# An expert's outputs turned two per step in its follower's first three steps, and its scatter-add issued in three parts

**Trace summary.** How to read it: one execution, slowest core, us unless ns; L and a number is a source line. 1 busy time by engine, 2 the same in 40 slices (tenths; PEclk the granted TensorE clock), 3 DMA queues, 4 the chain that set the end, 5 groups by cost and what they waited for, 6 DMA issues and landing times. The chain is left out here.

```text
span 3626.1 us, 63437 instructions
## 1 busy us (share of the span) xinstructions
PE 3187.4 (88%) x24739; PEld 3108.8 (86%) x24739; DVE 1708.3 (47%) x3202; ACT 1371.3 (38%) x2323; POOL 746.6 (21%) x485
## 2 busy tenths in 40 slices
PE   5999999789939999629999999999999999999970
PEld 5999999689937888629999999999999999999970
DVE  6100000367844665445555554555455554555436
ACT  6211111378833433204434344334344444444422
POOL 1555200244402222200010101011101101110016
PEclk9999999899979999759999999999999999999995
DMA  3334222466543333125656556655655565656635
GB/s 112 124 128 139 87 70 64 123 135 134 120 154 107 125 115 119 61 81 147 192 179 193 150 179 192 181 166 179 197 176 169 175 188 175 189 163 185 187 88 203
DMA packets 491122, 530.51 MB, mean 146 GB/s; under 512 B 77137, under 2 KB 454881, under 8 KB 486929
## 3 DMA queue, kind: packets, MB, share of 16 engines
q1 hardware_dynamic: 407264, 432.49, 39.0%
q0 software_dynamic: 81328, 86.25, 9.2%
q10 hardware_dynamic: 2304, 8.39, 0.6%
HBM read 440.06 MB, written 86.66 MB: 145 GB/s over the span
## 5 line engine op out<-in xcount | busy, mean ns | idle before, releaser
L100 PE MATMUL moe_sums<-moe_x_hi,moe_w_lo 128*128 128x258 f32 x3072 | 894.9, 291 | 56.4 <-DVE moe_x_lo L2110 43.0
L102 PE MATMUL moe_sums<-moe_x_hi,moe_w_hi 128*128 128x258 f32 x3072 | 882.8, 287 | 0.0
L101 PE MATMUL moe_sums<-moe_x_lo,moe_w_hi 128*128 128x258 f32 x3072 | 882.7, 287 | 0.0
L2094 DVE TENSOR_TENSOR moe_w_lo<-moe_stage,moe_w_hi 128x2048 fp32r<-128x2048 f32 (+1 forms) x320 | 653.2, 2075 | 369.4 <-ACT moe_w_hi L2037 361.7
L100 PEld LDWEIGHTS moe_sums<-moe_x_hi,moe_w_lo 128*128 128x128 f32 x3072 | 597.9, 195 | 59.4 <-issue 57.2
L2037 ACT ACTIVATE moe_w_hi<-moe_stage 128x2048 fp32r<-128x2048 f32 (+1 forms) x320 | 543.2, 1733 | 170.1 <-DMA moe_stage<-in_w_e_gate 76.5
L101 PEld LDWEIGHTS moe_sums<-moe_x_lo,moe_w_hi 128*128 128x128 f32 x3072 | 600.0, 195 | 0.0
L102 PEld LDWEIGHTS moe_sums<-moe_x_hi,moe_w_hi 128*128 128x128 f32 x3072 | 595.6, 194 | 0.0
L100 PE MATMUL moe_sums<-moe_h_hi,moe_w_lo 128*128 128x258 f32 x1536 | 444.3, 289 | 15.4 <-DVE moe_w_lo L2094 13.9
L102 PE MATMUL moe_sums<-moe_h_hi,moe_w_hi 128*128 128x258 f32 x1536 | 434.7, 283 | 0.0
L101 PE MATMUL moe_sums<-moe_h_lo,moe_w_hi 128*128 128x258 f32 x1536 | 434.2, 283 | 0.0
(11 more groups left out here) (219 smaller groups left out, 5666.6 us busy)
## 6 DMA issues: line engine op xcount, KB each, us to landing
moe_stage<-in_w_e_gate SPq DMA_DIRECT2D x96, 1024.0 KB, 7.4
moe_stage<-in_w_e_up SPq DMA_DIRECT2D x96, 1024.0 KB, 7.6
moe_stage<-in_w_e_down SPq DMA_DIRECT2D x128, 768.0 KB, 5.2
u_t<-inp_u_out SPq DMA_DIRECT2D x26, 1032.0 KB, 5.0
mrg_gate<-u_t SPq DMA_DIRECT2D x56, 256.0 KB, 3.2
inp_w_stage<-in_w_in SPq DMA_DIRECT2D x26, 512.0 KB, 6.1
mid_early_fold<-in_seq_dft POOLq DMA_DIRECT2D x24, 350.4 KB, 5.5
inp_x_in<-in_x SPq DMA_DIRECT2D x16, 512.0 KB, 3.6
```

The lines of the kernel that those rows point to most:

```text
L100: pe.matmul(out, w_lo, x_hi, start=first, stop=False)
L101: pe.matmul(out, w_hi, x_lo, start=False, stop=False)
L102: return pe.matmul(out, w_hi, x_hi, start=False, stop=last)
L2094: dve.tensor_tensor(w_lo[:, s, :w], stage[:, s, :w], w_hi[:, s, :w].bitcast(F32), ALU.subtract).then_inc(w_lo_made, 1)
```

**Old kernel.**

| what | us |
|---|---|
| median of 3 runs | 3632.92 (3624.05 to 3640.22) |
| the profiled execution: its own time | 3627.86 |
| its span | 3626.1 |
| TensorE busy | 3187.4 (88%) |
| VectorE busy | 1708.3 (47%) |
| ScalarE busy | 1371.3 (38%) |
| GpSimd busy | 746.6 (21%) |
| scatter-adds on GpSimd, 48 of them | 131.5, mean 2.739 each, median 8.9 from issue to landing |
| gathers on GpSimd, 48 of them | 101.2, mean 2.109 each, median 11.9 from issue to landing |
| ScalarE waiting for a gate block's load, 1740 to 3540 us | 71.5 in 14 waits |
| ScalarE waiting for a down block's load, same stretch | 65.6 in 15 waits |

**Computes.**

```python
def expert_choice_moe(h, w_router, w_gate, w_up, w_down):
    B, L, _ = h.shape                       # L = 2064 tokens of 1024 features
    cap = CAPACITY_FACTOR * L // N_EXPERTS  # 258
    aff = jax.nn.softmax(jnp.einsum('bld,de->ble', h, w_router).astype(jnp.float32), axis=-1)
    g, idx = lax.top_k(jnp.swapaxes(aff, 1, 2), cap)
    bidx = jnp.arange(B)[:, None, None]
    xg = h[bidx, idx]
    a = jnp.einsum('becd,edf->becf', xg, w_gate)
    b = jnp.einsum('becd,edf->becf', xg, w_up)
    y = jnp.einsum('becf,efd->becd', jax.nn.silu(a) * b, w_down)
    y = y * g[..., None].astype(y.dtype)
    return jnp.zeros_like(h).at[bidx, idx].add(y)
```

**Change tried.** TensorE turns two output pieces in each of the follower's first three gate/up steps and none in the other three; VectorE scales them in the same steps. GpSimd waits for the two halves of one group of rows, then issues that group's scatter-add; each of the three has its own wait and its own tick (a small instruction that orders the queue). The semaphores of the attention stage are cleared and freed at its end, with a barrier of all engines.

```diff
@@ attention_and_fourier @@
                         probs_high(*head_at(n - TURN_LAG))
+        m.clear_semaphores()
@@ experts, tensor @@
                         gate_and_up(e, step // 2, step % 2)
                         if earlier:
-                            turn_y(e - 1, step)
+                            for v in range(2 * S)[2 * step:2 * step + 2]:
+                                turn_y(e - 1, v)
@@ experts, vector @@
                             if earlier:
-                                output(e - 1, step)
+                                for v in range(2 * S)[2 * step:2 * step + 2]:
+                                    output(e - 1, v)
@@ experts, gpsimd @@
-                def scatter(e, n):
-                    pool.wait_ge(y_scaled, 2 * S * (e + 1))
+                def scatter(e, s, n):
+
+                    pool.wait_ge(y_scaled, 2 * S * e + 2 * s + 2)
                     pool.wait_ge(token_out_set, e + 1)
-                    if not (isinstance(e, int) and e == 0):
+                    if s == 0 and not (isinstance(e, int) and e == 0):
 
                         pool.wait_ge(scattered, 16 * S * e)
                     tick(n)
-                    for s in range(S):
-                        pool.indirect_dma_start(dram["total"], bass.IndirectOffsetOnAxis(ap=token_out[:, s:s + 1], axis=0),
-                                                y_rows[:, s, :], None, compute_op=ALU.add).then_inc(scattered, 16)
+                    pool.indirect_dma_start(dram["total"], bass.IndirectOffsetOnAxis(ap=token_out[:, s:s + 1], axis=0),
+                                            y_rows[:, s, :], None, compute_op=ALU.add).then_inc(scattered, 16)
 
                 def body(e, earlier, following):
+                    n = 4 * e - 2 if earlier else 1
                     if following:
-                        gather(e + 1, 2 * e if earlier else 1)
+                        gather(e + 1, n)
+                        n = n + 1
                     if earlier:
-                        scatter(e - 1, 2 * e + 1 if following else 2 * e)
+                        for s in range(S):
+                            scatter(e - 1, s, n + s)
...
-                scatter(N_EXPERTS - 1, 2 * N_EXPERTS - 1)
+                for s in range(S):
+                    scatter(N_EXPERTS - 1, s, 4 * N_EXPERTS - 3 + s)
```

**After the run.** Run time went down by 1.6%.

The kernel after took 3571.57 us (median of 4 runs, 3567.81 to 3573.40), the kernel before 3629.94 us beside it (median of 4, 3624.05 to 3640.22). The ratio is 0.9838, with a 95% interval from 0.9818 to 0.9858: faster by 58 us, or 1.6%. The two profiled executions have spans of 3626.1 and 3568.6 us, 57.5 us apart.

A forecast was written before the change was run, and what follows sets the result against it. TensorE, busy almost throughout the expert stage, was taken to set the time. From 3632.9 us, less 32 at the seams and 2.5 at the end, plus 2 for clearing semaphores: about 3600 us, range 3562 to 3636 us.

The forecast's parts named there:

- The main cause: At expert seams: scatter-adds share DMA engines with last down and next gate blocks; moving them some 40 us forward wins 32 us.
- The chain from the scatter-adds to a late gate block to TensorE's wait: At a seam: scatter-adds make the gate load late, ScalarE's rounding waits 5.22 us, x_lo stands behind it; 42.1 us in 11 waits.
- The waits at the seams (between two experts) and their clock, 42 and 22 us: At expert seams: vanished waits win 42 us, clock 2 us at each of 11; 64 us in all, about half expected.
- The half that was kept back: Of the seams' 64 us only 32 expected: loads may stay late otherwise, and gather plus scatters delay some gate/up blocks.
- The gather and the scatter-adds together would delay gate/up blocks, the way to 3675 us: Gate/up steps: TensorE stalls 3 us in each of 15 experts, seams keep theirs; chance of slower by over 0.5%: 0.08.
- The stage's end, 3 us less half a microsecond for two more ticks: At the expert stage's end: first scatter needs two outputs instead of six, 3 us won, half lost to ticks; 2.5 us.
- The clearing of semaphores after attention, 2 us lost: After the attention stage: the added clearing of semaphores costs about 2 us.

**Why the prediction was right.**

The forecast was 3600 us, a gain of 32.5 us; measured were 3571.57 us, a gain of 58 us. The direction held, the mechanism held in its main line, and the time lies in the range. The size of the gain was forecast at little more than half, and the terms below say where.

**The main cause.** An expert's three scatter-adds (its outputs, added to the total by GpSimd's transfers) no longer run beside the last down blocks and the next expert's first gate block. A kernel like the one after, but with these transfers held until the sixth gate/up step of the following expert, took 3641.25 us against 3630.8 before; the kernel after takes 3571.57. Without any scatter-add the kernel before took 3551.29 us. So their place in time is worth the whole of the measured 58 us.

**The chain from the scatter-adds to a late gate block to TensorE's wait.** Its outline held: the 71.5 us that ScalarE waited for gate blocks fell to nothing, and with them TensorE's 42.1 us of waits on x_lo, the low part of the next expert's input rows. But the gate block is not the only way. With the scatter-adds put back behind the sixth step, ScalarE waited 84.6 us for down blocks and 41.3 for gate blocks, and TensorE 50.5 us for low parts of weights and 2.1 for x_lo. With the turning of before and the scatter-adds in three parts, the gate blocks cost ScalarE only 7.2 us and the kernel still took 3617.24 us. The prediction named the last down blocks as sharing the DMA engines, but priced the wait on x_lo alone.

**The waits at the seams (between two experts) and their clock, 42 and 22 us, were put at 64 us, of which half was forecast.** The size was off. It was 58 us in the expert stage: it ran from the first scaled output piece at 1762.9 us to the last at 3520.1 us before, and from 1767.8 to 3466.8 us after, which is 1757.2 against 1699.0 us. The half that was kept back, for loads late for other reasons and new delays in the gate/up steps, was a guess and did not have to be: after the change ScalarE waits for loads 11.5 us in all. The two parts were, however, not of the sizes given. The idle time fell by 30.4 us and not by 42.1, because 13 waits of about 3.1 us come out from under the old ones. The same 13 show when the scatter-adds are left out altogether (41.1 us). The waits on the weights' low parts, 13.9 us in 9, which the sum left out, went too. The clock gave 27.1 us and not 22: the same 24739 multiplications took 3160.3 us instead of 3187.4. That the full 64 us come so near to the 58 is partly luck, as the terms are off in both directions; and the 5 us of clock are no more than executions of one kernel differ by (0.939 to 0.943 in the four without scatter-adds, where 0.001 is about 3.4 us).

**The gather and the scatter-adds together would delay gate/up blocks, the way to 3675 us.** Such delays did not reach TensorE: the median landing time of a gate block between 2000 and 3300 us fell from 7.4 to 5.1 us. That of a down block rose from 5.2 to 11.8 us, since those are the blocks that are now loaded meanwhile, but they are issued two steps ahead, and ScalarE waited at most 1.7 us for one.

**The stage's end, 3 us less half a microsecond for two more ticks.** It was 3.3 us: 32.2 us from the last six pieces to the final norm before, 28.9 us after. No run shows the half microsecond: from the first to the last issue of the last three scatter-adds are 5.5 us before and 5.6 us after.

**The clearing of semaphores after attention, 2 us lost.** No run shows this term, and it can't be told apart. The first scaled output piece started 4.9 us later in the kernel after, but in kernels without the clearing it started at 1769.6 us (no scatter-adds), 1760.5 us (80 rows) and 1771.3 us (plain scatter), against 1762.9 us before. The start of the stage moves by more than the clearing could cost from one profiled execution to another.

**Which part of the change does it.** Two pieces per step alone, with the scatter-adds in one block, gave 3578.32 us. Three parts alone gave 3617.24 us. There the parts issued after the fourth and sixth step still meet the down blocks (69.4 us of ScalarE's waits). The early turning has nearly all of the gain; the parts add some 7 us by the medians, 3 of them at the end, with intervals that overlap.

**What to carry to other kernels.**

When a load is late at one place of a loop, look for another queue's transfers just ahead of it, and judge them by how long they keep their engines and not by their bytes: 1 MB of scatter-add beside 19 MB of weights per expert, in the wrong place, cost 58 us over the kernel. Move them to where the loads are issued furthest ahead, or shorten their stay (80 rows instead of 86, or no adding, gave as much as moving them: 3566 and 3571 us; both runs leave out part of the result, and show only what the stay costs). And where one wait is longest, the next may lie right beneath it: here about 3.1 us at each of 13 seams between experts came out when the load was on time.

**What the runs showed of the hardware that was not expected.**

- A scatter-add of 86 rows held a small part of the DMA engines for long: q0 had 37.0, 33.6 and 28.1% of 16 engines in successive 5 us with DMA engines idle beside it. Cut to 80 rows it had 52.2 and 49.4% and was done in about 10 us. Of its 4 KB packets some 5.5 were in flight at a time with 86 rows, and 12 to 14 with 80.
- Adding cost engine time beyond moving: the same 2112 packets took 106 us of engine time with the adding and 67 us without, and one packet of 4 KB 0.33 and 0.16 us. The issue was longer only where 86 rows and adding came together: its median time on GpSimd was 2.48 us with 86 rows added, and 1.43 us both for 80 rows added and for 86 rows plainly written.
- A busy DMA queue shows at the issuer: SyncE's issue of a gate block, 0.37 us as a rule, took up to 8.1 us in the kernel before and at most 0.38 us in the kernel after, where instead that of a down block took up to 3.1 us.
- Thirteen waits of TensorE of about 3.1 us at the seams answer to nothing in the list of waits. They fit the jumps back of TensorE's loop over the experts 1 to 14: there are 13 of those, and the seams into expert 1 and into expert 15, where the loop is entered and left, have no such wait. In each of the 13 gaps a transfer of 16 KB on the queue for instructions (q8) starts within 0.3 us of TensorE's stopping (at 2553.60 us in the gap from 2553.37 to 2556.60 us). So TensorE may well wait for its instructions there; no run tested it.
